# Feed-forward chunks: the product of gate and up on VectorE is moved ahead of the chunk's third weight split

## What was changed

VectorE's `hidden_units(c)` is issued in chunk c itself, between `parts(3)` and `parts(4)`. Before, it stood at the head of the next turn, behind `parts(4)`. The product for the second token tile of chunk 0 is written ahead of chunk 1, where it comes in the same place as before, and the separate call behind the loop falls away. Every operation and wait is kept; TensorE, ScalarE and the DMA queues have the same programs.

```diff
                 def chunk(c, parts):
 
-                    if isinstance(c, int) and c == 1:
-                        first_hidden_units(1)
-                    else:
-                        hidden_units(c - 1)
                     parts(2)
                     hidden_T(c - 1)
                     parts(3)
+                    hidden_units(c)
                     parts(4)
...
                 first_hidden_units(0)
                 feed(base + 1)
+                first_hidden_units(1)
                 chunk(1, part_of(base + 2))
                 with eng.Fori(2, CHUNKS - 1) as c:
                     chunk(c, part_in_loop(c))
                 last = base + 3 * (CHUNKS - 1) - 1
                 done[0] = last + 2
-                hidden_units(CHUNKS - 2)
                 feed(last)
                 hidden_T(CHUNKS - 2)
                 feed(last + 1)
```

## The program it belongs to

```python
def rms_norm_2(x, g):
    xf = x.astype(jnp.float32)
    y = xf * lax.rsqrt(jnp.mean(xf * xf, axis=-1, keepdims=True) + NORM_EPS)
    return (y * g.astype(jnp.float32)).astype(x.dtype)

def swiglu(x, w_gate, w_up, w_down):
    return (jax.nn.silu(x @ w_gate) * (x @ w_up)) @ w_down
...
        h = rms_norm_2(x, ffn1_norm[l])
        x = x + FFN_RESIDUAL_WEIGHT * swiglu(h, ffn1_w_gate[l], ffn1_w_up[l], ffn1_w_down[l])
...
        h = rms_norm_2(x, ffn2_norm[l])
        x = x + FFN_RESIDUAL_WEIGHT * swiglu(h, ffn2_w_gate[l], ffn2_w_up[l], ffn2_w_down[l])
```

## Baseline

| | before |
|---|---|
| measured, median of three | 1100.5 us |
| the profiled execution's own time | 1099.94 us |
| its span in the profile | 1098.2 us |
| TensorE (PE) busy | 1037.1 us, 94% |
| VectorE (DVE) busy | 555.3 us, 51% |
| ScalarE (ACT) busy | 428.0 us, 39% |
| mean granted TensorE clock | 0.978 of full speed |
| chain that ended last | PE 77%; DVE 8%; issue 5%; ACT 5% |

### Its profile

How to read it: one execution, slowest core, us unless ns; L and a number is a source line. 1 busy time by engine, 2 the same in 40 slices (tenths; PEclk the granted TensorE clock), 3 DMA queues, 4 the chain that set the end, 5 groups by cost and what they waited for, 6 DMA issues and landing times.

```text
span 1098.2 us, 13293 instructions
## 1 busy us (share of the span) xinstructions
PE 1037.1 (94%) x5337; PEld 793.8 (72%) x5337; DVE 555.3 (51%) x844; ACT 428.0 (39%) x564; POOL 48.5 (4%) x57
## 2 busy tenths in 40 slices
PE   7989889999999999999999999978999999999997
PEld 6877777654444458878788899855888888877875
DVE  5477463122222255444546547497656665444443
ACT  4365232322222144343344444384344344444342
POOL 2330000000000000000000000010100010000000
PEclk9999899999999999999999999888999999999999
DMA  8864385999999957555654555411165637555540
GB/s 287 259 228 153 154 349 196 380 418 420 422 421 421 421 170 257 189 185 165 190 187 153 192 177 188 138 54 39 50 239 190 192 115 229 173 191 159 185 153 38
DMA packets 101820, 239.59 MB, mean 218 GB/s; under 512 B 11666, under 2 KB 56810, under 8 KB 86282
## 3 DMA queue, kind: packets, MB, share of 16 engines
q1 hardware_dynamic: 99850, 229.05, 58.0%
q0 software_dynamic: 1920, 9.85, 2.6%
HBM read 237.81 MB, written 3.43 MB: 220 GB/s over the span
## 4 chain that ended last, share of the span: by engine, by line
PE 77%; DVE 8%; issue 5%; ACT 5%; SPq 2%; DMA 2%; POOL 1%; DVEq 0%; ACTq 0%; POOLq 0%
PE banks L1072 17%; PE banks L1074 16%; PE banks L1073 16%; PE banks L1368 8%; PE banks L1393 5%; ACT weights_hi L678 4%; PE banks L1348 3%; PE banks L1377 3%; DMA raw_weights<-in_w_in 2%; DVE stage L2136 1%; DVE weights_lo L1787 1%; PE banks L1079 1%; PE banks L1089 1%; PE banks L1492 1%; SPq L488 1%
## 5 line engine op out<-in xcount | busy, mean ns | idle before, releaser
L1787 DVE TENSOR_TENSOR weights_lo<-raw_weights,weights_hi 128x2048 fp32r<-128x2048 f32 x116 | 265.7, 2291 | 215.4 <-ACT weights_hi L678 215.2
L678 ACT ACTIVATE weights_hi<-raw_weights 128x2048 fp32r<-128x2048 f32 x116 | 221.7, 1912 | 171.7 <-PE banks L1074 154.1
L1072 PE MATMUL banks<-weights_hi,normed_T_hi 128*128 128x512 f32 (+1 forms) x624 | 248.9, 399 | 9.8 <-DVE stage L2136 7.6
L1074 PE MATMUL banks<-weights_hi,normed_T_lo 128*128 128x512 f32 (+1 forms) x624 | 243.4, 390 | 0.0
L1073 PE MATMUL banks<-weights_lo,normed_T_hi 128*128 128x512 f32 (+1 forms) x624 | 242.6, 389 | 0.0
L1072 PEld LDWEIGHTS banks<-weights_hi,normed_T_hi 128*128 128x128 f32 x624 | 118.4, 190 | 42.0 <-DVE stage L2136 13.3
L1074 PEld LDWEIGHTS banks<-weights_hi,normed_T_lo 128*128 128x128 f32 x624 | 118.0, 189 | 25.2
L1073 PEld LDWEIGHTS banks<-weights_lo,normed_T_hi 128*128 128x128 f32 x624 | 118.4, 190 | 22.6
L1072 PE MATMUL banks<-weights_hi,ffn_hidden_T_hi 128*128 128x512 f32 x160 | 62.4, 390 | 0.0
L1074 PE MATMUL banks<-weights_hi,ffn_hidden_T_lo 128*128 128x512 f32 x160 | 62.3, 389 | 0.0
L1073 PE MATMUL banks<-weights_lo,ffn_hidden_T_hi 128*128 128x512 f32 x160 | 62.2, 389 | 0.0
(11 more groups left out here) (358 smaller groups left out, 1664.6 us busy)
## 6 DMA issues: line engine op xcount, KB each, us to landing
raw_weights<-in_w_in SPq DMA_DIRECT2D x38, 1024.0 KB, 5.0
raw_weights<-in_ffn_w_gate SPq DMA_DIRECT2D x44, 512.0 KB, 3.9
raw_weights<-in_ffn_w_up SPq DMA_DIRECT2D x44, 512.0 KB, 4.9
raw_weights<-in_ffn_w_down SPq DMA_DIRECT2D x22, 1024.0 KB, 4.8
stage<-in_w_down SPq DMA_DIRECT2D x14, 1024.0 KB, 12.1
expert_weights<-in_w_gate SPq DMA_DIRECT2D x12, 1024.0 KB, 11.2
expert_weights<-in_w_up SPq DMA_DIRECT2D x12, 1024.0 KB, 13.2
expert_weights<-in_w_down SPq DMA_DIRECT2D x12, 1024.0 KB, 14.3
```

The costliest lines, as they stand in the source:

```text
L678: ins = eng.activation(w_hi[:, slot, :], raw, ACT.Copy)
L1072: eng.matmul(dst, x[0], w[0], start=first_one, stop=False)
L1074: return eng.matmul(dst, x[1], w[0], start=False, stop=last_one)
L1787: ins = eng.tensor_tensor(w_lo[:, slot, :], raw, w_hi[:, slot, :], ALU.subtract)
```

## A guess before measuring

TensorE was taken to bound both feed-forwards, stopping once per chunk: 18 times 0.57 us is 10.3 us, with restart gain and loop jump taken as about equal, so 10 us off to 1090.3 us, range 1087.5 to 1095.5 us.

## Timing with the edit

Change in run time: -1.1%.

The changed kernel takes 1087.94 us, the median of four runs (1084.62 to 1089.52); the kernel before took 1099.4 us beside it (four runs, 1097.68 to 1100.85). The ratio is 0.9889 with a 95% interval of 0.9868 to 0.991, so 9.9 to 14.5 us came off, 11.5 us by the medians and 12.2 us by the ratio. The forecast was 1090.3 us.

What follows compares the result with a forecast made beforehand.

Steps and rivals of the forecast that it cites:

- The main cause: At 18 chunk edges in both feed-forwards, TensorE waits about 0.57 us for VectorE's product; the change should remove this.
- the moment at which the product ends: On VectorE, the product was to run from about 974.5 to 975.4 instead of ending at 979.37.
- slack: At a chunk's edge, TensorE's condition was to be met 3.4 us ahead of the end of the down matmuls.
- the restart behind a stop: First TensorE matmuls behind a stop run long, 0.50 against 0.39 us; perhaps another 0.1 us each, 1.8 us, comes back.
- the gap: TensorE's next gate and up matmul starts at 979.42 instead of about 978.85: 0.57 us, times 18 is 10.3 us.
- the loop's jump: TensorE's jump back, hidden by the wait so far, might keep part of each 0.57 us; taken as about equal to the restart.
- The case in which the jump takes up nearly the whole gap: Strongest way to no gain: TensorE's jump back keeps the stop in 16 of 18 places, kernel about 1099 us.

## Afterwards

### Why the forecast had the right mechanism and some of its sizes wrong

**The main cause, and the forecast had it.** The forecast said that TensorE stops once per chunk, at 18 places, because the product of gate and up stood behind the third weight split on VectorE, and that the change takes the stop away. The runs show it. The period of a chunk fell from 17.57 to 16.85 us, 18 times 0.72 us or 13.0 us in all, and the two feed-forwards each became 6.5 us shorter. The measured time fell from 1099.4 to 1087.94 us, 11.5 us, with an interval of 9.9 to 14.5 us that holds the 13.0. With the new place in the first feed-forward alone, only that one became shorter, 184.3 against 190.8 us, while the second stayed at 197.0 us, and the kernel took 1092.6 us, where the kernel before took 1100.57 us beside it.

**Whether it was the moment or the place.** The forecast argued with the moment at which the product ends. With the product put between two halves of the third split, so still behind half of it, the kernel took 1088.36 us with a period of 16.84 us; the product then ended 0.56 us ahead of TensorE's next matmul. With 2.8 us of other VectorE work put ahead of the product in the changed kernel it took 1086.31 us, period 16.85 us. With 4.15 us of such work it took 1103.31 us, period 17.68 us, beside 1100.57 us for the kernel before: more than the slack of 3.5 us, and the stop was back. The slack was forecast at 3.4 us. The Trainium skill, page "Perfetto Trace Analysis", section "Optimizing Scalar/DVE Operations", says that where VectorE isn't saturated but causes bubbles on another engine, breaking up its instructions may let work end sooner; the run with the split in two halves agrees, 1088.36 against 1100.57 us.

**The step that missed: the restart behind a stop.** The forecast took 0.57 us for the gap and 0.1 us for the long first matmul behind it. The gap was right, the rest too small. In the kernel before, the ten steps behind a stop's first matmul, from 979.42 on, take 2.42 us, and those in the changed kernel from 967.89 on take 2.26 us. The second and the eleventh matmul of each, first the kernel before:

```profile
979.75 0.39 PE L1073 MATMUL banks<-weights_lo,normed_T_hi 128*128 128x512 f32 x1
...
981.84 0.39 PE L1073 MATMUL banks<-weights_lo,normed_T_hi 128*128 128x512 f32 x1
```

And the kernel after:

```profile
968.11 0.39 PE L1073 MATMUL banks<-weights_lo,normed_T_hi 128*128 128x512 f32 x1
...
970.15 0.39 PE L1073 MATMUL banks<-weights_lo,normed_T_hi 128*128 128x512 f32 x1
```

That is 0.16 us per stop (0.15 us by the period, 17.57 - 16.85 - 0.57, and so 2.7 us in all), where 1.8 us were forecast. Most of it is the very first step, 0.33 against 0.22 us; the nine behind it take 0.232 against 0.227 us on average. The run with the stop brought back gave 0.13 us (period 0.83 us longer, gap 0.70 us).

**The other step that missed: the loop's jump.** The forecast held that the jump back in TensorE's loop, hidden behind the wait till then, could leave a gap about as large as the restart, so that both cancel and 10 us remain. The jump costs nothing that can be seen: in the changed kernel the step across it, from 967.66 to 967.89, is 0.23 us, as any other. By the Trainium skill, page "Advanced Engine Details and Errata", section "Control Flow Timing", a compare-and-branch takes about 108 ns and a branch-always about 51 ns; an estimate from that page for the loop's 16 turns, with one of each in every turn, would be 2.5 us, and the trace shows none of it at the edge. With the jump at zero and the restart at 0.15 us the sum is 18 x (0.57 + 0.15) = 13.0 us. Of the 3.0 us that the forecast's 10 us lack, 1.8 us are the jump that was set against the restart without a measurement, 0.9 us the restart's size, and 0.3 us the gaps' 10.3 us taken as 10. The first is the step that weighs most.

**The range.** Its low end, 1087.5 us, left no room beyond that sum: from the 1100.5 us that the forecast started from, 13.0 us less is 1087.5 us itself, and from the 1099.4 us measured beside the changed kernel it is 1086.4 us, below it. Two of the four runs, 1084.62 and 1087.35 us, lie below it too, and the median of 1087.94 us only 0.4 us above. The forecast time, 1090.3 us, lay 2.4 us above the median. The terms that the rows held in full, the gap and the restart, should have made the likeliest case, with the range on both sides of it, and the jump belonged into the range and not into the sum. The case in which the jump takes up nearly the whole gap and the kernel ends at about 1099 us did not occur. It counted 16 places; the loop has eight turns in each feed-forward, so these are 14 jumps back and two exits, and the changed kernel has a gap at none of them.

### What to carry to other kernels

An engine that works through its program in order can be 51% busy and still stop the one that bounds the kernel: look at what stands between the input's arrival and the short operation that the bounding engine waits for, and put that operation ahead of long work whose input comes later anyway. Read the worth of such a stop from the period of the loop and not from the idle time in the list of waits, and multiply by the places: here the list gave 7.6 us, the gaps 10.3 us, and the period 13.0 us. The list counts only from the modelled end of the last matmul, 979.01 us, and not from the moment at which the next would have started, 978.85 us. And coming earlier pays only up to the need: with the product 0.56, 0.68 or 3.5 us ahead of it the period was the same, and leads between none and 0.56 us were not measured.

### What the runs showed of the hardware

- A wait of TensorE costs more than its gap. The first step behind it is 0.33 to 0.34 instead of 0.22 to 0.23 us and the next nine are a little longer too, 0.13 to 0.16 us in all, behind gaps of 0.57 and of 0.70 us alike. One difference stands beside it in the traces: without a stop the weight load of 0.19 us starts 0.23 us ahead of its matmul (967.66 and 967.89), and behind a stop both start at 979.42. That this is why the first step is longer is not shown.
- From the end of VectorE's product to the start of TensorE's matmul it is 0.05 us (979.37 to 979.42, and 982.60 to 982.65). At the stop behind the exit of TensorE's loop it is 0.15 us (1067.20 to 1067.35), and the gap 0.66 us. What takes the further 0.1 us there is not shown; without a stop the same edge is 0.23 us, as any other.
- The part ahead of the first feed-forward varies from one execution to the next. In the six profiled kernels, whose code is the same up to there, its last addition to the residual starts at 400.9 to 408.2 us. So a comparison of two profiled spans alone would have given 15.3 us; the stage marks gave 13.0 us.
